# Transposed rows as eight column planes, and mask rows loaded in two pieces, in a hybrid decoder step

### What does this kernel compute?

```python
def compress_rows(rows, pe, w1, b1, w2, b2):      # rows (n, 2048, 64)
    ch = rows.reshape(n, s // 16, 16, d)
    first = jnp.einsum('nmjd,jdf->nmf', ch, w1[:16])
    second = jnp.einsum('nmjd,jdf->nmf', ch, w1[16:])
    pe_term = jnp.einsum('jd,jdf->f', pe, w1)
    hid = jax.nn.silu(first[:, :-1] + second[:, 1:] + pe_term + b1)
    return hid @ w2 + b2
```

### Which lines change?

`raw0` and `raw1` keep their shape, but their 1024 columns are read as eight planes: column j of every window of 8 lies in plane j, 128 columns long. `pair_columns` is that view. The moving operand of a product is now 2 runs of 127 neighbouring columns. The order is made by the copies out of PSUM: each still moves 64 x 256 elements, but reads PSUM with a step of 8 words (pages) or 16 words (prompt rows; a step of 2 before) and writes 8 runs of 32 words. The counts of transposes, copies and products stay the same. The mask rows are loaded as 32 + 2 rows each, so that SP issues four transfers for two.

```diff
+def pair_columns(raw):
+    return raw[:, :, :, :].rearrange("p i s (j m) -> p i s j m", m=P)
...
-                c = slice(t % 4 * 256, t % 4 * 256 + 256)
+                m = slice(t % 4 * 32, t % 4 * 32 + 32)
                 for i in range(2):
                     for half in range(2):
-                        last = a.copy(k.raw0[half * HD:(half + 1) * HD, i, t // 4, c],
-                                      k.ps[i * HD:(i + 1) * HD, 6 + t % 2, half * 256:(half + 1) * 256])
+                        last = a.copy(pair_columns(k.raw0)[half * HD:(half + 1) * HD, i, t // 4, :, m],
+                                      k.ps[i * HD:(i + 1) * HD, 6 + t % 2, half * 256:(half + 1) * 256].rearrange("d (m j) -> d j m", j=8))
...
             for i in range(2):
-                sp.dma_start(staging[stage_rows[i], :], k.extra_dram[i]).then_inc(z["blk_in"], 16)
+                first = stage_rows[i].start
+                for n, size in ((0, NBLK), (NBLK, 2)):
+                    sp.dma_start(staging[first + n:first + n + size, :], k.extra_dram[i, n:n + size]).then_inc(z["blk_in"], 16)
...
-                    last = m.matmul(bank[:, 0:S, 0:M], w1[:, i, j, :], rawT[gi % 2][:, i, 0:S, j:j + 8 * (M - 1) + 1:8],
+                    last = m.matmul(bank[:, 0:S, 0:M], w1[:, i, j, :], pair_columns(rawT[gi % 2])[:, i, 0:S, j % 8, j // 8:j // 8 + M],
                                     start=(j == 0), stop=(j == 15))
...
-            bank, c = k.ps[:, 3 + t % 2, :], slice(b4 * 256, (b4 + 1) * 256)
+            bank, m = k.ps[:, 3 + t % 2, :], slice(b4 * 32, (b4 + 1) * 32)
+            order_in = "d (t m j) -> d t j m" if kind == "page" else "d (m j t) -> d t j m"
             for i in range(2):
                 for half in range(2):
-                    src = slice(half * 256, (half + 1) * 256) if kind == "page" else slice(half, GT, 2)
-                    last = copy(rawT[gi % 2][half * HD:(half + 1) * HD, i, s, c], bank[i * HD:(i + 1) * HD, src])
+                    src = bank[i * HD:(i + 1) * HD, :].rearrange(order_in, t=2, j=8)[:, half]
+                    last = copy(pair_columns(rawT[gi % 2])[half * HD:(half + 1) * HD, i, s, :, m], src)
...
-                dve.wait_ge(z["blk_in"], 32)
+                dve.wait_ge(z["blk_in"], 64)
```

### What did one profiled run look like?

One profiled execution on the slowest core, in us unless ns is written; L12 is line 12 of the kernel. 1 busy time (PEld: TensorE's weight loads), 2 busy tenths in 40 slices (PEclk: granted clock), 3 DMA queues, 4 the chain that ended last, 5 costly groups with the idle time before them and its releaser, 6 DMA issues. The chain is left out here.

```text
span 2045.6 us, 23911 instructions
## 1 busy us (share of the span) xinstructions
PE 1867.0 (91%) x8467; PEld 1329.9 (65%) x8499; DVE 1056.1 (52%) x2098; ACT 637.8 (31%) x1154; POOL 126.4 (6%) x218
## 2 busy tenths in 40 slices
PE   6699999999999999983999896799999997978998
PEld 1587877877887788741655793344445445976886
DVE  0367646954875487451356565455555535414332
ACT  3325434344343423240321361233333331202100
POOL 3111110000000000000130000000000002000000
PEclk9699999999999999996799655899999996558999
DMA  7537565444544466442521001010100004204441
GB/s 251 169 123 232 186 207 216 154 161 144 216 170 155 145 184 216 155 160 81 167 80 43 25 19 47 11 32 11 32 11 26 1 1 113 74 1 161 135 142 53
DMA packets 145092, 230.58 MB, mean 113 GB/s; under 512 B 14486, under 2 KB 98103, under 8 KB 144502
## 3 DMA queue, kind: packets, MB, share of 16 engines
q1 hardware_dynamic: 117475, 162.03, 24.6%
q0 software_dynamic: 15920, 53.55, 7.2%
q10 hardware_dynamic: 11579, 13.48, 2.2%
HBM read 175.27 MB, written 56.15 MB: 113 GB/s over the span
## 5 line engine op out<-in xcount | busy, mean ns | idle before, releaser
L649 PE MATMUL ps<-h_hi,w_hi 128*128 128x512 f32 x832 | 341.4, 410 | 1.1 <-DVE c_u L999 1.1
L651 PE MATMUL ps<-h_lo,w_hi 128*128 128x512 f32 x832 | 325.7, 391 | 0.0
L650 PE MATMUL ps<-h_hi,w_lo 128*128 128x512 f32 x832 | 325.2, 391 | 0.0
L2239 PE MATMUL ps<-pT,values 128*65 128x512 f32 x412 | 217.1, 610 | 1.0
L2301 ACT ACTIVATE pT<-ps 128x512 f32<-128x512 f32 x206 | 123.0, 597 | 295.4 <-PE ps L2226 195.7
L2381 DVE TENSOR_REDUCE part_max<-ps 128x1 f32<-128x512 f32 (+3 forms) x272 | 143.1, 558 | 123.3 <-PE ps L2254 49.2
L1030 DVE SCALAR_TENSOR_TENSOR c_acc<-c_u,par,c_acc 128x512 f32<-128x512 f32 x240 | 180.1, 751 | 6.8
L649 PEld LDWEIGHTS ps<-h_hi,w_hi 128*128 128x128 f32 x832 | 157.3, 189 | 37.2 <-issue 6.0
L650 PEld LDWEIGHTS ps<-h_hi,w_lo 128*128 128x128 f32 x832 | 157.4, 189 | 35.9 <-issue 6.0
L651 PEld LDWEIGHTS ps<-h_lo,w_hi 128*128 128x128 f32 x832 | 156.8, 188 | 34.1
L1468 PE MATMUL ps<-raw,x_in 128*128 128x254 f32 (+1 forms) x320 | 137.7, 590 | 0.0
(11 more groups left out here) (615 smaller groups left out, 3102.1 us busy)
## 6 DMA issues: line engine op xcount, KB each, us to landing
w_hi<-split_weights SPq DMA_DIRECT2D x78, 512.0 KB, 3.6
w_lo<-split_weights SPq DMA_DIRECT2D x78, 512.0 KB, 4.5
w_raw<-in_w_in SPq DMA_DIRECT2D x26, 512.0 KB, 4.6
split_weights<-w_hi POOLq DMA_DIRECT2D x26, 512.0 KB, 5.6
split_weights<-w_lo POOLq DMA_DIRECT2D x26, 512.0 KB, 6.3
x_in<-in_x_prompt SPq DMA_DIRECT2D x4, 2048.0 KB, 10.9
tm<-in_x_prompt SPq DMA_DIRECT2D x16, 512.0 KB, 4.4
out_y_prompt<-y_out SPq DMA_DIRECT2D x16, 512.0 KB, 2.9
```

The costliest lines, as they stand in the source:

```text
L649: m.matmul(out, w_hi[:, b, kk, :], hh[:, kk, :], start=(kk == 0), stop=False)
L650: m.matmul(out, w_lo[:, b, kk, :], hh[:, kk, :], start=False, stop=False)
L651: return m.matmul(out, w_hi[:, b, kk, :], hl[:, kk, :], start=False, stop=(kk == KT - 1))
L2239: m.matmul(k.ps[0:VW, 5 + b, :], k.va[:, t, b, :], pT[:, i % NPT].rearrange("p h q -> p (h q)"), start=first, stop=end).then_inc(z["pv_don ...
```

### How fast was the old version?

| | us |
|---|---|
| median of 3 runs | 2050.8 |
| range of the runs | 2047.07 to 2051.19 |
| span of the profiled execution | 2045.6 |
| PE busy in the span | 1867.0 (91%) |
| DVE busy in the span | 1056.1 (52%) |
| ACT busy in the span | 637.8 (31%) |

### Did it help?

Change in run time: -2.8%.

| | before | after |
|---|---|---|
| median of the runs, same chip, us | 2048.93 (4 runs, 2041.31 to 2051.19) | 1990.53 (4 runs, 1986.62 to 1993.8) |
| ratio of the times, 95% interval | 1 | 0.9721 (0.9705 to 0.9738) |
| span of the profiled execution, us | 2045.6 | 1988.8 |
| PE busy in the span, us | 1867.0 | 1803.9 |
| DVE, ACT busy, us | 1056.1, 637.8 | 1056.0, 637.6 |

The changed kernel is faster by 58.4 us in the medians and by 56.8 us in the two spans. The forecast took 60.3 us off 2050.8; the median of the kernel before came out 1.9 us lower this time, so that 1990.5 is met to the digit by two small errors that cancel, which is luck. The terms are compared with the spans.

What follows compares the result with a forecast made beforehand. PE was taken to bound gather throughout, but for a gap at 952.8. Terms 12.7 + 5.9 + 12.0 + 14.0 + 8.9 + 6.8 = 60.3 us off 2050.8 gave 1990.5 us; forecast 1984 to 1998 us, chance 0.57.

Steps and rivals of the forecast that it cites:

- mask rows: Start of gather: rows split for more transfer engines land at 949, one-column rows start at 956 instead of 968.6; -12.7 us.
- The products: Blocks of 8 rows in gather: contiguous columns take 1.77 us instead of 3.65 at full clock, 3.5 against 3.69 at low.
- stretch a: Group 0 of gather, 30.1 us from turn 10: a DVE and ACT chain decides when group 1 may start; -5.9 us.
- rival 2: Clock doesn't hold: PE pauses, and eight blocks at half clock take 3.5 us each; +14, 2004 us; chance 0.12.
- Stretch b: Group 1 of gather, 36.0 us: 15.0 us less, but bursts of slot work cost 1 and page loads 2; -12.0 us.
- rival 3: Mask rows land late (-7) and page loads hold PE up for 8 us instead of 2; 2002 us; chance 0.10.
- Stretch c: Group 2 of gather, 36.7 us: 15.0 us less, of which bursts of work on DVE cost 1; -14.0 us.
- Stretch d: Group 3 of gather, 37.9 us: DVE, mainly with eight key turns, becomes the bound at 29.0 us; -8.9 us.
- Stretch e: Group 4 of gather, 18.0 us: 7.3 us less, half a microsecond lost to waits for DVE's small steps; -6.8 us.
- rival 1: Copies out of PSUM: steps cost double per element, 2.7 us a turn instead of 2.2; 2004 us; chance 0.10.
- Rival 4: Nothing late: bursts hide, and the full clock outlasts the shorter gap into the one-column rows; 1981 us; chance 0.09.
- Rival 5: Slower than before: PSUM copies in steps of 8 become the bound, 2068 us at 5 us a turn; chance 0.01.

Runs made afterwards that it cites:

- the prompt rows by ACT: Changed kernel with both prompt-row copies that DVE makes in group 3 given to ACT: 1992.24 us, ratio 0.9723.
- turn 15 by DVE: Changed kernel with the copy of turn 15 made by DVE instead of ACT: 1994.66 us, ratio 0.9725.
- The key step by ACT: Changed kernel with the middle one of each key turn's three DVE instructions, a copy between key tensors, made by ACT: 1986.74 us, ratio 0.9704.
- the parameters first: Changed kernel with SP's seven parameter loads ahead of the mask rows, and DVE's parameter copy ahead of its mask-row wait: 1982.22 us, ratio 0.9674.

### Why the prediction held, step by step

| term | forecast, us | measured in the spans, us |
|---|---|---|
| mask rows | -12.7 | -9.5 |
| stretch a | -5.9 | -5.4 |
| b | -12.0 | -11.8 |
| c | -14.0 | -11.9 |
| d | -8.9 | -9.4 |
| e | -6.8 | -7.4 |
| before gather, and behind it | 0 | -1.5 |
| sum | -60.3 | -56.8 |

The row before the last is the difference of the two profiles outside gather: its start came 2.15 us earlier and the rest was 0.7 us longer. The start of gather lies between 941.3 and 944.1 in all the kernels here, and kernels with the same trunk differ by as much (941.64 in the changed kernel, 944.07 with the prompt rows by ACT), so this is spread and no effect.

**The mask rows** are the term that was mis-sized most. The forecast had them landed 5 us after the start of gather; the first cast runs at 949.91, 8.3 us after it. That L1457 starts at 956.93, as the forecast's sign of being right had it, is luck: gather itself began 2.15 us sooner in this execution. The price of 4.4 us was the median of transfers of 512 KB elsewhere; here the rows share the engines with the parameters, ACT's small loads and the page loads. The DMA share says it: before, 0.54 and then 0.19 to 0.26 from 952.8 until the rows land at 961.6; after, 0.91 from 941.6 to 948.3. With 34 rows most of the engines' time was idle; with 32 + 2 it is nearly all taken. The bytes are not the bound: 166 GB/s move here, and 310 GB/s from 980 to 1000 in the same execution. Of the 1890 packets from 941 to 951, 1270 are under 512 bytes; that these small packets fill the engines' time is argued, no run changed them. The Trainium skill's rule that the forecast quoted ("DMA: Bandwidth & Descriptors", section "Why a DMA increments its semaphore by 16 and not by 1") is borne out in its direction by this share, but the 3.1 us worked out from it were further off than the 4.4: neither counted the other transfers. That the rest of the gap follows DVE's order was right: casts, copy, parameters, then L1457.

**The products** went as forecast: 1.72 to 1.73 us for 8 rows at full clock against 1.77, and 3.39 and 3.54 at the low clock (from 942.52 and 995.29) against 3.5. The argument behind it, that the clock doubled and the strided rows didn't get faster, so that not the array set their price, was confirmed by the runs with other steps.

**Stretch a** came out right in size in part by luck, while its mechanism held in the main: a chain over DVE and ACT, not PE, decides when group 1 starts. The copy of turn 12 starts 9.6 us behind turn 10, not 11.6, since block 2 gained too (2.67 us from start to start, 3.69 before) and the small rows between took 3.11 us instead of 3.69; from there to group 1 it is 15.1 us, not 12.6. The two errors cancel. The longer part is the issue time on ACT's queue, 6.46 us, which delayed copy 13. The trace of before shows 4.82 us for the same two issues, where PE's pace hid them, so the forecast could have seen it. Taking them away left the chain of slot work that the forecast had named, at its length (12.5 us). During PE's wait of 3.96 us the clock fell (1.00 until 992, 0.50 from 994 on), and the block behind it took 3.75 us: rival 2, in a single place.

**Stretch b** lost 0.7 us of PE's time and ran at 0.89 of the clock, for 1 to 3 us forecast. How near rival 3 was is seen in the kernel with turn 15 by DVE: a page late by 3.76 us and the clock with it, +7.4 in one execution.

**Stretch c** was 2.1 us worse: the forecast set 1 us for bursts, and PE waits for DVE's `m_diag` twice, 1.60 and 1.53 us. This slot work was always there; at a pace of 36.6 us PE never caught up with it.

**Stretch d** went as forecast: DVE's busy time, 27.3 us less what lies behind the last copy, was the right bound (28.6 against 29.0). The key step by ACT shows it.

**Stretch e** gained 0.6 us more than forecast: PE was busy all the time there, and the half microsecond set aside for waits on DVE wasn't lost.

**Copies**: 0 was right, rival 1 has fallen. Rival 4's longer clock didn't show after the change (the 64 rows took 13.82 us) but did in the kernel with the parameters first (12.13). Rival 5 had nothing to stand on.

What stays open: how much of a + b is the clock and how much the waits. The long waits there come with a fall of the clock behind them, a wait of 1.95 us with turn 15 by DVE too, while those of 1.60 and 1.53 us in stretch c don't; no run separated the two.

### What carries over to other kernels?

When a matmul's time doesn't change as the granted clock doubles, its operand may be what it waits for, as here: see how many of its words lie in 16 bytes, and let copies that run anyway make the order, if they don't get dearer. When the engine that was busy all the time becomes twice as fast, add up the next engine's busy time by stretch, not over the kernel: here that gave four of five stretches within a microsecond, one of them by errors that cancel, and the stretch with two small waits was the one that missed. A transfer's time from another stage was too low here, where more transfers were queued beside it; split for more engines, it shares them with all of these. And look at the queue that issues the big loads: what stands behind them waits, 6.46 us here.

### What was not expected of the hardware?

- For the moving operand of these float32 products the price of a step in SBUF has two values: 0.85 to 0.90 ns per column down to two words in 16 bytes, 1.7 to 1.8 ns with one, about the same for steps of 4, 8 and 16. At a clock of 0.50 (944.7 to 948.4 in the kernel before) strided rows cost the same 3.69 us a block as at 1.00 (3.64). Contiguous blocks lose their lead at the low clock: 3.59 and 3.75 us as a line, beside 3.87 for a strided one.
- DVE and ACT read PSUM with steps of 2, 8 and 16 words in the time of contiguous words: 422 and 367 ns for 64 x 256.
- Issuing two loads of `attn_gate` held ACT's queue for 6.46 us, long enough to delay a copy that PE waited for.
- A wait of PE of 4 us costs nearly 2 us more behind it, since the next block runs at the low clock (3.75 against 1.88 us as a line). Behind the pause of 3.76 us with turn 15 by DVE the clock was 0.50 until 1022, though PE was busy from 1011.54 on.
- The three changes of function on ACT between its copies of turns 13 and 15 take an ACT_TABLE_LOAD of 1.28 us each, 3.84 of the 5.2 us of slot work there.
